# Prompt threshold search: the count takes base and tested step as two operands, and GpSimd forms the base

**Trace summary.** The page is one execution under the profiler, slowest core; times in us unless marked ns, Lnnn a source line. Parts: engine busy times, 40 slices in busy tenths (PEclk is TensorE's granted clock), DMA queues, the critical chain, the costliest instruction groups (busy, mean ns, idle before and its releaser), DMA issues.

```text
span 2820.0 us, 47529 instructions; the slowest of 8 cores (2799.7 to 2820.0 us)
## 1 busy us (share of the span) xinstructions
PE 2333.5 (83%) x14780; PEld 1163.6 (41%) x14780; DVE 1767.6 (63%) x3151; ACT 1214.5 (43%) x1856; POOL 612.9 (22%) x1045
## 2 busy tenths in 40 slices
PE   5884533667677799999999798897988978999999
PEld 3442311434445444444444343343433434444444
DVE  2555889887776543566558566565665754566557
ACT  2554877878777625211223333343343435311120
POOL 2652344332333300000001122222232320000000
PEclk9996655778889899999999899999999998999999
DMA  7212220433344391111312136437355363111203
GB/s 137 83 42 68 83 45 2 73 60 63 61 76 82 56 207 28 31 31 31 60 31 52 46 120 140 116 112 157 112 135 128 112 141 62 31 31 31 45 1 124
DMA packets 114898, 214.64 MB, mean 76 GB/s; under 512 B 8832, under 2 KB 47232, under 8 KB 114656
## 3 DMA queue, kind: packets, MB, share of 16 engines
q0 software_dynamic: 57536, 98.36, 21.0%
q1 hardware_dynamic: 57120, 113.23, 12.7%
HBM read 252.37 MB, written 49.17 MB: 107 GB/s over the span
## 4 chain that ended last, share of the span: by engine, by line
PE 63%; DVE 13%; issue 10%; ACT 6%; POOL 4%; DMA 3%; POOLq 1%; DVEq 1%; ACTq 0%; SPq 0%
PE psall L1408 16%; PE psall L1435 16%; PE psall L1740 7%; PE psall L1726 4%; PE psall L1829 3%; PE psall L1321 2%; PE psall L723 2%; PE psall L746 1%; PE psall L724 1%; ACT junk L949 1%; POOL rs L267 1%; ACT pT L910 1%; DVE junk L1122 1%; DMA stb<-st_in 1%; DVE stb L2029 1%
## 5 line engine op out<-in xcount | busy, mean ns | idle before, releaser
L1435 PE MATMUL psall<-W,U 128*128 128x512 bf16 (+1 forms) x2176 | 476.2, 379 | 0.0
L1408 PE MATMUL psall<-HQ,W 128*128 128x512 bf16 (+1 forms) x2560 | 462.3, 343 | 0.2 <-ACT R L1461 0.2
L1517 DVE SCALAR_TENSOR_TENSOR x<-psall,nrs,x 128x512 f32<-128x512 f32 (+1 forms) x544 | 404.9, 749 | 58.2 <-PE psall L1435 3.9
L1461 ACT ACTIVATE R<-psall 128x512 bf16<-128x512 f32 (+1 forms) x320 | 160.9, 521 | 619.8 <-PE psall L1408 618.5
L1496 DVE TENSOR_TENSOR U<-R 128x512 bf16<-128x512 bf16 (+1 forms) x320 | 116.0, 377 | 344.4 <-ACT R L1461 344.4
L1408 PEld LDWEIGHTS psall<-HQ,W 128*128 128x128 bf16 x2560 | 216.6, 98 | 248.1 <-issue 8.3
L1435 PEld LDWEIGHTS psall<-W,U 128*128 128x128 bf16 (+1 forms) x2176 | 211.5, 99 | 252.3 <-issue 7.2
L1122 DVE TENSOR_SCALAR_CACHE_REDUCE junk<-acc,b_mid 128x640 bf16<-128x640 f32 (+6 forms) x168 | 237.2, 1412 | 27.2 <-POOL b_mid L994 7.7
L949 ACT ACTIVATE junk<-acc,b_mid 128x768 bf16<-128x768 f32 (+6 forms) x168 | 228.8, 1362 | 36.3 <-POOL b_mid L1004 22.7
L746 PE MATMUL psall<-Vall,pT 128*128 128x129 bf16 x1088 | 98.7, 240 | 77.0 <-ACT pT L910 55.3
L910 ACT ACTIVATE pT<-psall 128x1024 bf16<-128x1024 f32 (+1 forms) x144 | 139.3, 972 | 47.0 <-PE psall L724 28.0
(11 more groups left out here) (279 smaller groups left out, 3751.6 us busy)
## 6 DMA issues: line engine op xcount, KB each, us to landing
stb<-st_in SPq DMA_DIRECT2D x64, 512.0 KB, 4.7
r_s<-stb SPq DMA_DIRECT2D x64, 512.0 KB, 3.1
W<-w_mlp_in POOLq DMA_DIRECT2D x16, 1024.0 KB, 13.9
W<-w_mlp_out POOLq DMA_DIRECT2D x16, 1024.0 KB, 9.7
xs<-x_p SPq DMA_DIRECT2D x16, 512.0 KB, 4.5
x<-x_p SPq DMA_DIRECT2D x16, 512.0 KB, 8.6
RT<-rot SPq DMA_DIRECT2D x16, 512.0 KB, 6.0
y_p<-x SPq DMA_DIRECT2D x16, 512.0 KB, 2.7
```

The source lines that it names most:

```text
L1408: last = pe.matmul(k.ps[u % 4][:, 0:n], lhsT=k.W1[w1_slot(l, fg)][:, kc, ffc * 128:(ffc + 1) * 128], rhs=k.HQ[:, kc, t0:t0 + n], start=(kc ...
L1435: last = pe.matmul(k.ps[4 + u % 4][0:n, :], lhsT=k.U[fg % 2][:, j, cols(c)], rhs=k.W2[fg % 3][:, j, half * 512:(half + 1) * 512], start=(j ...
L1461: act.activation(out=k.R[u % 2][:, 0:n], in_=k.ps[u % 4][:, 0:n], func=AF.Relu).then_inc(*E.u_r.up(l, fg, ffc, ti))
L1517: v.scalar_tensor_tensor(out=half_of(k, c, half), in0=k.ps[4 + u % 4][0:n, :], scalar=k.nrs[0:n, c:c + 1], in1=half_of(k, c, half), op0=AL ...
```

**Starting point.**

| what | before |
|---|---|
| median of 3 runs (lowest) | 2829.28 us (2821.59) |
| profiled execution, slowest core, span | 2820.0 us |
| busy in the span: PE, DVE, ACT, POOL | 2333.5, 1767.6, 1214.5, 612.9 us |
| prompt counts of DVE (L1122) | 168, 237.2 us busy |
| 380 to 500 us (sample bisection, mostly): busy DVE, ACT, POOL | 107.8, 89.6, 54.0 of 120 us |
| 500 to 1004 us (rest of the attention stage): busy DVE, ACT, POOL, PE | 359.9, 390.1, 155.3, 360.2 of 504 us |
| sample midpoint, three GpSimd operations at 445.8 us | 0.26, 0.30 and 0.37 us |
| ScalarE's sample count (L954), its start to the end of its accumulator read | 1.27 us |

**Computes.**

```python
TOPK_MAX = 256

def dsa_select_attend(q, qi, wi, k, v, ki, q_pos, k_pos, topk, rel_bias):
    causal = k_pos[None, :] <= q_pos[:, None]
    idx = jnp.einsum('thd,sd->ths', qi.astype(F32), ki.astype(F32))
    score = jnp.einsum('th,ths->ts', wi.astype(F32), jax.nn.relu(idx))
    score = jnp.where(causal, score, -jnp.inf)
    _, sel = lax.top_k(score, topk)
    ks = jnp.take(k, sel, axis=0).astype(F32)
    vs = jnp.take(v, sel, axis=0).astype(F32)
    ...
```

**Patch.** VectorE no longer writes a midpoint. `flag` writes the step into `b_dst`, and the next count adds it to `b_base` inside the count, as a scalar_tensor_tensor with two tensor operands: the base, broadcast along the row, plus the step, compared with the scores. The first count of a search keeps the old form. `move` is gone. GpSimd forms the next base from base and step in `base_step`, which waits for `flag`, and at the end of a search it writes the final midpoint for the mask. In GpSimd's slot `base_step` stands behind the prompt midpoint of the first block and ahead of the sample midpoint and the gathers.

```diff
--- before.py
+++ after.py
@@ -1004,6 +1004,24 @@
         g.tensor_scalar(out=k.b_mid[:, s:s + 1], in0=k.b_st[:, s:s + 1], scalar1=k.b_mid[:, s:s + 1], scalar2=k.b_wh[:, s, back:back + 1],
                         op0=ALU.add, op1=ALU.subtract).then_inc(*E.c_mid[0].up(n, it))
 
+    def base_first(n):
+        s = slot_of(PAIRS[n][1])
+        g.wait_ge(*E.r_mid(PAIRS[n][1]))
+        g.tensor_scalar(out=k.b_base[:, 0:1], in0=k.b_mid[:, s:s + 1], scalar1=k.b_wh[:, s, 1:2], scalar2=None,
+                        op0=ALU.subtract).then_inc(*E.c_base.up(n, 0))
+
+    def base_step(n, it):
+        s, i, j = slot_of(PAIRS[n][1]), it % 2, (it + 1) % 2
+        g.wait_ge(*E.c_base(n, it))
+        g.wait_ge(*E.c_flag(n, it))
+        if it + 1 < NBIS:
+            back = min(it + 2, NBIS - 1)
+            g.tensor_scalar(out=k.b_base[:, j:j + 1], in0=k.b_dst[:, i:i + 1], scalar1=k.b_base[:, i:i + 1], scalar2=k.b_wh[:, s, back:back + 1],
+                            op0=ALU.add, op1=ALU.subtract).then_inc(*E.c_base.up(n, it + 1))
+        else:
+            g.tensor_scalar(out=k.b_mid[:, s:s + 1], in0=k.b_dst[:, i:i + 1], scalar1=k.b_base[:, i:i + 1], scalar2=None,
+                            op0=ALU.add).then_inc(*E.c_base.up(n, it + 1))
+
     def s_range_small():
         g.wait_ge(*E.s_rg(0))
         g.tensor_scalar(out=k.sb_mx[:], in0=k.sb_mx[:], scalar1=1.0, scalar2=k.sb_lo[:], op0=ALU.add, op1=ALU.subtract).then_inc(*ch.up())
@@ -1048,7 +1066,10 @@
         range_small(b)
     for n, it in SLOTS:
         gs = gslot(n, it)
+        if it == 0:
+            base_first(n)
         bisect(n, it)
+        base_step(n, it)
         if gs == SBIS_AT - 1:
             s_range_small()
         if 0 <= gs - SBIS_AT < NBIS:
@@ -1116,24 +1137,21 @@
         b = PAIRS[n][1]
         s, N = slot_of(b), 128 * (b + 1)
         if it:
-            v.wait_ge(*E.c_mid[1](n, it - 1))
+            v.wait_ge(*E.c_base(n, it - 1))
+            v.wait_ge(*E.c_flag(n, it - 1))
+            v.scalar_tensor_tensor(out=k.junk[1][:, 0:N], in0=k.b_base[:, (it - 1) % 2:(it - 1) % 2 + 1].to_broadcast([128, N]),
+                                   scalar=k.b_dst[:, (it - 1) % 2:(it - 1) % 2 + 1], in1=k.acc[s][:, 0:N], op0=ALU.add, op1=ALU.is_le,
+                                   accum_out=k.b_cnt[:, s:s + 1]).then_inc(*E.c_cnt[1].up(n, it))
         else:
             v.wait_ge(*E.r_mid(b))
-        v.tensor_scalar(out=k.junk[1][:, 0:N], in0=k.acc[s][:, 0:N], scalar1=k.b_mid[:, s:s + 1], scalar2=0.0,
-                        op0=ALU.is_ge, op1=ALU.add, accum_out=k.b_cnt[:, s:s + 1]).then_inc(*E.c_cnt[1].up(n, it))
+            v.tensor_scalar(out=k.junk[1][:, 0:N], in0=k.acc[s][:, 0:N], scalar1=k.b_mid[:, s:s + 1], scalar2=0.0,
+                            op0=ALU.is_ge, op1=ALU.add, accum_out=k.b_cnt[:, s:s + 1]).then_inc(*E.c_cnt[1].up(n, it))
 
     def flag(n, it):
         s = slot_of(PAIRS[n][1])
         v.wait_ge(*E.c_cnt[1](n, it))
-        v.tensor_scalar(out=k.b_st[:, s:s + 1], in0=k.b_cnt[:, s:s + 1], scalar1=255.5, scalar2=k.b_wh[:, s, it:it + 1],
+        v.tensor_scalar(out=k.b_dst[:, it % 2:it % 2 + 1], in0=k.b_cnt[:, s:s + 1], scalar1=255.5, scalar2=k.b_wh[:, s, it:it + 1],
                         op0=ALU.is_ge, op1=ALU.mult).then_inc(*E.c_flag.up(n, it))
-
-    def move(n, it):
-        s = slot_of(PAIRS[n][1])
-        v.wait_ge(*E.c_flag(n, it))
-        back = it + 1 if it + 1 < NBIS else it
-        v.tensor_scalar(out=k.b_mid[:, s:s + 1], in0=k.b_st[:, s:s + 1], scalar1=k.b_mid[:, s:s + 1], scalar2=k.b_wh[:, s, back:back + 1],
-                        op0=ALU.add, op1=ALU.subtract).then_inc(*E.c_mid[1].up(n, it))
 
     def s_count(it):
         v.wait_ge(*(E.s_mid(it - 1) if it else E.s_mid0(0)))
@@ -1152,7 +1170,7 @@
             v.memset(k.b_mid[:, 0:2], -1.0e29).then_inc(*ch.up())
             v.wait_ge(*ch.now())
         else:
-            v.wait_ge(*E.c_mid[1](n, NBIS - 1))
+            v.wait_ge(*E.c_base(n, NBIS))
         for i in (1, 0):
             if n and i == 0:
                 v.wait_ge(*E.c_mid[0](n, NBIS - 1))
@@ -1278,7 +1296,6 @@
         for b in seq_at(gs, IDX_AT):
             index_low(b)
         norms(l_slot(n, it))
-        move(n, it)
         if gs == SRANGE_AT:
             s_range()
         if gs == SMASK_AT:
@@ -2117,6 +2134,8 @@
     k.b_mid = a.take("b_mid", [128, 4], F32)
     k.b_cnt = a.take("b_cnt", [128, 4], F32)
     k.b_st = a.take("b_st", [128, 4], F32)
+    k.b_base = a.take("b_base", [128, 2], F32)
+    k.b_dst = a.take("b_dst", [128, 2], F32)
     k.b_rec = a.take("b_rec", [128, 4], F32)
     k.b_wh = a.take("b_wh", [128, 4, NBIS + 1], F32)
     k.sb_lo = a.take("sb_lo", [NS, 1], F32)
@@ -2327,7 +2346,8 @@
     E.r_mid = Event(nc, "r_mid", rng)
     steps = [(n, it) for n in range(1, NPH) for it in range(NBIS)]
     E.c_cnt = [Event(nc, "c_cnt%d" % i, steps) for i in range(2)]
-    E.c_mid = [Event(nc, "c_mid%d" % i, steps) for i in range(2)]
+    E.c_mid = [Event(nc, "c_mid0", steps)]
+    E.c_base = Event(nc, "c_base", [(n, it) for n in range(1, NPH) for it in range(NBIS + 1)])
     E.c_flag = Event(nc, "c_flag", steps)
     E.m_b = Event(nc, "m_b", [b for pr in PAIRS for b in pr[::-1]])
     E.wo_in = dma_event(nc, "wo_in", [0])
```

**Effect.** Change in run time: +3.4%.

| | before | after |
|---|---|---|
| median (lowest), us | 2825.44 (2820.61), 4 runs | 2917.2 (2914.03), 4 runs |
| ratio | | 1.0335, 95% interval 1.0317 to 1.0353 |
| span of the profiled execution, slowest core | 2820.0 us | 2922.8 us |

The kernel became 92 us slower. The medians are over all runs, and one of the four before was a slow one (3105.91 us); the ratio is of fast runs alone and gives 95 us. The page of the kernel after: first the busy time of each engine, then the groups of instructions (busy us, mean ns of one | idle before, and what ended it).

What follows compares the result with a forecast made beforehand. VectorE was taken to set the pace in the sample bisection, and later to be one of three engines at 71 to 77%. Terms -30 + 55 + 12 gave +37 us on about 2825, so 2862 us, range 2815 to 2920.

Steps and rivals of the forecast that it cites:

- the likeliest case: Whole kernel: time stays within 2% of the kernel before, chance 0.60.
- The mechanism: GpSimd beside VectorE's two-input count: an operation lasts until the count ends, 0.73 us instead of 0.30.
- held-up midpoints of ScalarE's block add about 12 us over the other slots: Slots outside the sample search: GpSimd's midpoint operations for ScalarE's block are delayed, about +12 us.
- the sample term: Sample search: base and sample operations come largely after the count, 1.5 to 3 us on each of 24 slots, +55 us.
- The credit for the move: VectorE without the move: about 0.35 us back per slot it limits; -8, -5 and -17 us, -30 in all.
- The way to the other side: GpSimd's small operations get in ahead of the count, sample search stays hidden: about 2785 us; faster by over 2%, chance 0.06.

**Why the prediction was wrong.**

The kernel became slower as forecast, but by 92 us and not by 37. At 2917.2 us it lies just inside the upper end of the range (2920) and over 2885 us, where 0.34 of the chance stood; the likeliest case was a change within 2%.

In what follows a phase is the time from one pair's masks to the next (median of 8 cores): the first has the gathers of the index keys, the second nearly all of the sample search, the five later ones the sample attention.

**The main cause of the measured outcome** is the form of VectorE's count together with the base operation on GpSimd. As a scalar_tensor_tensor with two tensor operands in SBUF the count takes no longer on VectorE (1417 ns against 1412), but a small GpSimd operation that starts beside it does not end before it. With the one-input form put back, and GpSimd's operations, their order and all waits kept (the step left out of the comparison and always zero, so the thresholds differ), the kernel took 2841.11 us, 1.0053 of the time before, against 1.0335 for the change: 80 of the 92 us hang on the form (1.0335 less 1.0053, of 2825). GpSimd's base operation took 0.41 us there and 0.82 in the change. The form needs company for this: put alone into the kernel before, without base operations, it cost 36 us (ratio 1.0128).

**The mechanism was foreseen.** The prediction read from one GpSimd operation, 0.73 us beside a two-input operation and 0.30 without, that such an operation lasts until the other ends. The traces bear it out. Of GpSimd's tensor_scalar operations that start at least 0.6 us before the end of a two-input count, 69 per core in the change and 48 with the two-input count alone, none ends before the count does; of those that start so beside a one-input count, 96 per core in the kernel before and 155 with the one-input count put back into the change, every one does. In the change 103 of the 128 that start within any prompt count end about 0.24 us (0.08 to 0.32) after it (median length 0.86 us in the change, 0.37 before). The Trainium skill, in "SBUF — State Buffer", section "Who interferes with whom", states that a VectorE instruction with two SBUF inputs contends with a GpSimd instruction that reads SBUF, and that one with at most one SBUF input outside its two-port modes does not. This case's traces agree on both: the base operation has a mean of 0.82 us with the first kind of count, 0.41 with the second.

**The step that failed is the term "held-up midpoints of ScalarE's block add about 12 us over the other slots".** It was priced at about a fifth of the sample term, and no row was read for it. Outside the phase of the sample search the change lost 70 us: 20.3 in the phase of the index gathers and 49.8 in the five later phases. In the kernel before with the two-input count alone, these five lost 36.7 us with no base operation at all. There ScalarE waits for the two GpSimd operations that move its own midpoint (idle before its count 75.0 us against 36.3), and the gathers' issue is held up as well. The trace of before had the premise: beside the block's accumulations a GpSimd operation already took 0.73 us, and the count that was to become such an operation takes 0.61 to 2.22 us by pair, is VectorE's longest operation in 131 of 168 slots, and was to change in 161 of them and not in 24. With the base operation as a third one per slot the five phases lost 49.8 us.

**The sample term was right in kind and too large.** It was put at 55 us, 1.5 to 3 us on each of 24 slots. Without the move and without base operations the sample counts came 4.20 us apart, in the change 5.61: 1.4 us a slot, about 34 us over the search. Against the kernel before, where they came 4.49 us apart, 27 us of that are left. In 16 of 22 slots the path was the one described: the base operation held until the count's end, then three sample operations, then both sample counts (in one such slot VectorE stood idle for 1.61 us). In the other 6 the base operation was over before the count started, 0.36 us long as a rule. It needs both parts of the change. With the two-input form alone that phase lost 3.0 us, with the base operation in place and a one-input count it came out even (-0.1; without the base operation it had gained 7.0), with both it lost 23.1.

**The credit for the move was too large.** It was put at 30 us, of which 17 in the slots after 500 us. With the one-input count and no base operations the kernel gained 12 us (2813.7 us, ratio 0.9958). Of the removed 0.35 us per slot the index and sample phases gave back 3.0 and 7.0 us, against 5 and 8 reckoned; the five later phases gave nothing (489.9 us against 488.4). The prediction had assumed that VectorE, 71% busy there beside two engines about as busy, sets the pace 4 times in 10; no such share shows in the time.

**The index phase was overlooked.** GpSimd's gathers of the index keys stand behind the base operation, which waits for VectorE's flag. With the one-input count and the base in place that phase took 137.1 us against 121.7, and 124.4 with the base operation moved behind the gathers. ScalarE's idle time for the gathered keys in this phase rose from 9.2 us before to 30.2 in the change and 31.5 with the one-input count and the base in place. The base operation and its wait, with a one-input count, cost 27 us in all (1.0053 less 0.9958, of 2825): 18.4 in the index phase, 6.9 in the sample phase, 1.3 later.

So the loss is made up of -12 for the move, +27 for the base operation and its place, +80 for the form; the three ratios give 95 us, the medians 92. The shares hold for this order of the parts: of the 80 us, 36 come from the form alone, and some 44 only where the base operation is there too.

**The way to the other side**, GpSimd getting in ahead of the count, happened in part: over the whole stage 75 of 160 base operations per core start before the next count, 6 of 22 in the sample search. It did not keep the sample search hidden.

**What is not separated.** TensorE's granted clock was a little lower in the three phases after the sample search (0.74, 0.78 and 0.83 after, 0.76, 0.82 and 0.90 before, slowest core), and its busy time over the stage rose from 445 to 455 us. That can follow from the longer waits; no run shows how much of it lies in the 92 us.

**What to carry to other kernels.**

Before an operand is folded into a long VectorE operation as a second SBUF tensor, look at what GpSimd does beside it: the fold is free on VectorE and can hold a small GpSimd operation until the long one ends, here 80 us for 161 counts that took no longer themselves (36 us where GpSimd had no base operation). Price the hold on every operation of the other engine that overlaps, not only on the new one; those 36 us came from operations that were there already. The place of an operation that waits costs as well, even if it is short: 20 us here for 0.4 us of work that stood ahead of the gathers and the sample midpoint. And an operation that is taken off a busy engine is worth its time only in the stages where that engine ends last: 12 us of a possible 59 (168 times 0.35 us) came back here.

**What the runs showed of the hardware that was not expected.**

The issue of an indirect DMA from GpSimd is held by a two-input count too, and then runs nearly its full length behind it. With the two-input form alone put into the kernel before, one gather of the sample attention starts 0.22 us after the count and takes 2.92 us, that is until 0.92 us after the count's end, while its neighbour, beside no count, takes 0.95 us. Over that run's 8 cores, the issues that started within a count and took more than 1.2 us, 17 per core, end at a median of 0.82 us after the count. In the kernel before, the 33 per core that started beside the one-input count had a mean of 1.00 us. How much of the 36 us that the two-input form alone cost hangs on the gathers, and how much on the two midpoint operations, was not separated.
